# First norm taken as the input lands, one remainder on GpSimd, last taps and last norm regrouped, in a fused Mamba, attention and conformer stack

**Trace summary.** How to read it: one execution, slowest core, us unless ns; L and a number is a source line. 1 busy time by engine, 2 the same in 40 slices (tenths; PEclk the granted TensorE clock), 3 DMA queues, 4 the chain that set the end, 5 groups by cost and what they waited for, 6 DMA issues and landing times.

```text
span 2080.8 us, 23301 instructions
## 1 busy us (share of the span) xinstructions
PE 1983.6 (95%) x9166; PEld 1596.2 (77%) x9166; DVE 1112.6 (53%) x1343; ACT 787.6 (38%) x1010; POOL 170.1 (8%) x120
## 2 busy tenths in 40 slices
PE   5889999999999999799999999899999999999997
PEld 3665678887688887688888888788777888888885
DVE  6774243225544699854555543543365745555434
ACT  4432233235532555462222222453464632222223
POOL 4400000000000345320000000200000100000000
PEclk9978999999999999899999999999899999999998
DMA  9211123221123211212222232222101222222221
GB/s 367 67 41 43 59 81 102 101 81 41 41 101 101 81 61 61 71 62 83 99 101 101 86 116 101 82 81 101 41 1 51 74 89 92 90 101 101 101 101 61
DMA packets 26443, 177.71 MB, mean 85 GB/s; under 512 B 2817, under 2 KB 4993, under 8 KB 5890
## 3 DMA queue, kind: packets, MB, share of 16 engines
q1 hardware_dynamic: 24784, 167.24, 23.4%
q10 hardware_dynamic: 1586, 9.44, 1.1%
HBM read 174.57 MB, written 2.10 MB: 85 GB/s over the span
## 4 chain that ended last, share of the span: by engine, by line
PE 80%; DVE 10%; ACT 5%; issue 3%; POOL 0%; ACTq 0%; DVEq 0%
PE PS L539 21%; PE PS L541 21%; PE PS L540 21%; DVE PS L1974 3%; PE PS L975 2%; PE PS L985 2%; PE PS L605 1%; PE PS L607 1%; PE PS L606 1%; PE PS L793 1%; DVE ADA L1599 1%; PE PS L796 1%; PE PS L846 1%; PE PS L827 1%; ACT X L1364 1%
## 5 line engine op out<-in xcount | busy, mean ns | idle before, releaser
L539 PE MATMUL PS<-H,WH 128*128 128x512 f32 (+1 forms) x1616 | 625.5, 387 | 36.4 <-POOL L L434 14.1
L541 PE MATMUL PS<-H,WL 128*128 128x512 f32 (+1 forms) x1616 | 618.3, 383 | 0.0
L540 PE MATMUL PS<-L,WH 128*128 128x512 f32 (+1 forms) x1616 | 617.9, 382 | 0.0
L1549 DVE TENSOR_TENSOR WL<-RAW,WH 128x2048 fp32r<-128x2048 f32 x137 | 316.7, 2311 | 277.1 <-ACT WH L1015 276.6
L539 PEld LDWEIGHTS PS<-H,WH 128*128 128x128 f32 x1616 | 306.4, 190 | 103.5 <-POOL L L471 13.5
L1015 ACT ACTIVATE WH<-RAW 128x2048 fp32r<-128x2048 f32 x145 | 276.6, 1908 | 214.4 <-PE PS L541 178.4
L541 PEld LDWEIGHTS PS<-H,WL 128*128 128x128 f32 x1616 | 305.9, 189 | 58.7
L540 PEld LDWEIGHTS PS<-L,WH 128*128 128x128 f32 x1616 | 306.1, 189 | 58.1 <-issue 0.7
L434 POOL TENSOR_TENSOR L<-X,H 128x512 fp32r<-128x512 f32 x32 | 45.4, 1430 | 1382.6 <-ACT H L1366 761.7
L1435 ACT ACTIVATE TT<-TT 128x512 f32<-128x512 f32 x44 | 27.8, 632 | 310.4 <-DVE TT L2177 310.4
L539 PE MATMUL PS<-FH,WH 128*128 128x512 f32 (+1 forms) x376 | 142.8, 380 | 0.0
(11 more groups left out here) (327 smaller groups left out, 2700.3 us busy)
## 6 DMA issues: line engine op xcount, KB each, us to landing
RAW<-w SPq DMA_DIRECT2D x148, 1024.0 KB, 4.9
ADA<-w_ada ACTq DMA_DIRECT2D x4, 1024.0 KB, 23.7
ADA<-w_ada SPq DMA_DIRECT2D x4, 1024.0 KB, 23.0
GA<-w_gate SPq DMA_DIRECT2D x1, 4096.0 KB, 12.1
PWR<-w_ple ACTq DMA_DIRECT2D x2, 1024.0 KB, 4.9
out<-X SPq DMA_DIRECT2D x8, 256.0 KB, 2.1
X<-x_t SPq DMA_DIRECT2D x2, 512.0 KB, 6.3
X<-x_t ACTq DMA_DIRECT2D x2, 512.0 KB, 6.8
```

Of the source, the lines that this page charges most:

```text
L539: nc.tensor.matmul(ps, wh, xh, start=start, stop=False, skip_group_check=skip)
L540: nc.tensor.matmul(ps, wh, xl, start=False, stop=False, skip_group_check=skip)
L541: return nc.tensor.matmul(ps, wl, xh, start=False, stop=stop, skip_group_check=skip)
L1549: v.tensor_tensor(WL[:, p], RAW[:, p], WH[:, p].bitcast(F32), ALU.subtract).then_inc(w_lo, 1)
```

**Old kernel.**

| | before |
|---|---|
| time, three runs | 2085.36, 2081.32, 2077.81 us (median 2081.32) |
| profiled execution, its own time / span | 2082.64 us / 2080.8 us |
| TensorE matmul busy | 1983.6 us (95%) |
| VectorE / ScalarE / GpSimd busy | 1112.6 (53%) / 787.6 (38%) / 170.1 us (8%) |
| mean granted TensorE clock | 0.974 |
| rounding of a slot (ScalarE L1015) / remainder (VectorE L1549), mean | 1908 ns / 2311 ns |
| condition row (ADA, 1 MB), issue to landing, median | 23.7 us (ScalarE's queue), 23.0 us (SyncE's) |
| part of X (512 KB), issue to landing, median | 6.8 us, 6.3 us |

**Computes.**

```python
def first_block(...):
    ada = jax.nn.silu(c) @ w_ada + b_ada
    shift, scale, gate = jnp.split(ada, 3, axis=-1)
    h = _rmsnorm(x, norm_w) * (1.0 + scale[:, None, :]) + shift[:, None, :]
    proj = jnp.einsum("bsd,de->bse", h, w_in)      # xbc, q, z, k, v, ... and a few small columns
    y_ssm = _ssd_branch(...)                       # causal conv of 4 taps on xbc, silu, scan, rmsnorm
    y_att = _fox_branch(...)                       # attention with forget gates
    merged = g_ssm * (y_ssm @ w_proj_ssm) + g_att * (y_att @ w_proj_att)
    x = x + gate[:, None, :] * (merged @ w_out)
    return _rmsnorm(x, final_norm_w)

def second_block(x, ...):
    for i in range(2):
        if i == 0:
            mix = conformer_conv(...)   # pw1, a * sigmoid(g), 31-tap depthwise conv, layer norm, silu, pw2
        else:
            mix = stick_breaking_attention(q, k, v) @ b_wo
        x = layer_norm(DN_ALPHA * x + mix, ...)
        ffn = (silu(dwconv3(x @ w_gate)) * (x @ w_up)) @ w_down
        ple = jax.nn.sigmoid(x @ ple_w_gate) * (p @ ple_w_proj)
        x = layer_norm(DN_ALPHA * x + ffn + ple, ...)
    return x
```

**Patch.**

- First norm: the squares go into XN as each pair of X lands, ahead of the copy of the condition row; VectorE adds them to two sums, so two matmuls take the mean instead of four. One over the deviation comes from ScalarE's Ln and Exp instead of Sqrt and VectorE's reciprocal. VectorE takes both of the first two condition rows before the remainders of slots 0 and 1.
- Slots: the remainder of slot 2 is made by GpSimd. ScalarE rounds slots 2 and 3 right after the first H; in the conv stage (xbc) a step splits the slot two ahead instead of one.
- Last taps of the conformer: the result of the last chunk's taps goes to bank 7 instead of 6, and its matmuls wait for VectorE's first tap of that chunk (the last reader of bank 7) instead of the sum of the chunk before, which VectorE makes after its seventh tap.
- Half norms: half 1 of the last pair is added before the scaling of half 0, and its squares come ahead of the first outputs.
- Before q1: the rounding of slot q1+1 moves from ScalarE to VectorE, and its remainder waits for the norm's last low part.
- Last norm: both halves' statistics come first; three of the eight pair-halves are shifted and scaled by GpSimd from copies in SBUF (MR); the outputs are in another order.

```diff
...
@@ -477,6 +480,7 @@
                     first_lo(m - 2)
             first_lo(KC - 2)
             first_lo(KC - 1)
+            weight_lo(2)
             pool.wait_ge(gate_in, 16)
             pool.wait_ge(crow_copy, 1)
...
@@ -501,6 +505,15 @@
             ln_lo("conv", YL, CV, YH)
             for stage in ("pw2", "down0", "wo"):
                 ln_lo(stage, L, X, H)
+
+            for h, p in ((0, 2), (0, 3), (1, 3)):
+                x = pair(X, p, cols(h))
+                pool.wait_ge(mr_ready, h + 1)
+                pool.wait_ge(st_acc, 2 * LN_AFTER["down1"] + 2)
+                own.did(nc.gpsimd.tensor_tensor(x, x, MR[:, h, 0, :].unsqueeze(1).to_broadcast([P, 2, HT]), ALU.subtract))
+                own.settle()
+                nc.gpsimd.tensor_tensor(x, x, MR[:, h, 1, :].unsqueeze(1).to_broadcast([P, 2, HT]),
+                                        ALU.mult).then_inc(pool_lt, 1)
 
         @block.sync
...
@@ -525,10 +538,9 @@
             if n % 2:
                 sp.wait_ge(w_lo, NSLOTS - 2)
                 sp.dma_start(RAW[:, 0], w[NSLOTS - 1]).then_inc(raw_in[0], 16)
-            for h in range(2):
-                for p in range(NP):
-                    sp.wait_ge(out_ready, 2 * (NP * h + p + 1))
-                    sp.dma_start(pair(out, p, cols(h)), pair(X, p, cols(h))).then_inc(out_done, 16)
+            for n, (h, p) in enumerate(((0, 0), (0, 1), (0, 2), (1, 0), (0, 3), (1, 1), (1, 2), (1, 3))):
+                sp.wait_ge(out_ready, 2 * (n + 1))
+                sp.dma_start(pair(out, p, cols(h)), pair(X, p, cols(h))).then_inc(out_done, 16)
             sp.wait_ge(out_done, 16 * KC)
...
             for b in range(2):
                 nc.tensor.matmul(PS[:, 6 + b, :], ONEC[0:1].to_broadcast([1, P]), CROW[0:1, b * T:(b + 1) * T], start=True,
                                  stop=True).then_inc(crow_ps, 1)
-            norm(N_X)
+            for i in range(2):
+                pe.wait_ge(xsq_sum, i + 1)
+                nc.tensor.matmul(NB, MEANC.to_broadcast([P, P]), XN[:, 4 * i, :], start=i == 0,
+                                 stop=i == 1).then_inc(xsq_done, 1)
 
             for k in range(KC):
...
@@ -867,10 +882,12 @@
                 n = PE_LAST if m == KC - 1 else PE_TAPS
                 pe.wait_ge(dg_ready, m + 1)
                 pe.wait_ge(hc_lo, m + 1)
-                if m:
+                if m == KC - 1:
+                    pe.wait_ge(cm_done, 1)
+                elif m:
                     pe.wait_ge(cv_ready, m)
                 for k in range(n):
-                    mm = product(PS[:, 6, :], DG[:, p, 0, k, :], DG[:, p, 1, k, :], HCH[:, p, k:k + T],
+                    mm = product(PS[:, 6 + m // (KC - 1), :], DG[:, p, 0, k, :], DG[:, p, 1, k, :], HCH[:, p, k:k + T],
                                  HCL[:, p, k:k + T], k == 0, k == n - 1)
                 mm.then_inc(cp_ps, 1)
...
@@ -1057,23 +1074,32 @@
             tables("silu_and_others")
             act.wait_ge(c_in, 16)
             a(CROW[0:1], CROW[0:1], ACT.Silu).then_inc(c_ready, 1)
+            for p in range(NP):
+                act.wait_ge(x_in[p], 16)
+                a(pair(XN, p), pair(X, p), ACT.Square).then_inc(xsq_ready, 1)
+            tables("natural_log_exp_and_others")
             act.wait_ge(crow_ps, 2)
             a(CROWS[:], CROWP, ACT.Copy).then_inc(crow_copy, 1)
             act.wait_ge(const_ready, 6)
-            squares(N_X, X, lambda p: act.wait_ge(x_in[p], 16))
+            act.wait_ge(xsq_done, 2)
+            own.did(a(TT[:, 3, :], NB, ACT.Ln, bias=EPS_RMS))
+            own.settle()
+            a(RSTD, TT[:, 3, :], ACT.Exp, scale=-0.5).then_inc(rstd_ready, 1)
             split_hi(Step(0), 1, 0)
+            split_hi(Step(0), 1, 1)
 
             for m in range(KC):
-                if m == 1:
-                    split_hi(Step(0), 1, 1)
+                if m == KC - 1:
+                    act.wait_ge(sw_in, 16)
+                    a(SWH[:], SWR[:], ACT.Copy).then_inc(sw_hi, 1)
                 act.wait_ge(ada_ready, m + 1)
                 act.wait_ge(t_ready, m + 1)
                 a(H[:, m, :], XN[:, m, :], ACT.Identity, bias=ADAV[:, m:m + 1], scale=GX[:, m:m + 1])
                 a(XN[:, m, :], XN[:, m, :], ACT.Identity, bias=ADAV[:, m:m + 1],
                   scale=GX[:, m:m + 1]).then_inc(hi_ready, 1)
-            act.wait_ge(sw_in, 16)
-
-            a(SWH[:], SWR[:], ACT.Copy).then_inc(sw_hi, 1)
+            tables("silu_and_others")
+            split_hi(Step(0), 1, 2)
+            split_hi(Step(0), 1, 3)
 
             def gate_sums(ms):
...
@@ -1082,14 +1108,13 @@
                       accum_out=ADAV[:, 2 * KC + m:2 * KC + m + 1]).then_inc(gate_sum, 1)
 
             def xbc(s, p):
-                if s.first == COUNT["xbc"] - 1:
-                    split_hi(Step(0), 1, SLOT0["q"] + 1)
+                if s.first >= 2:
+                    split_hi(s, 1, SLOT0["xbc"] + 2)
                 gate_sums(range(0, 4) if s.first == 2 else range(4, KC) if s.first == 3 else ())
                 act.wait_ge(bank_free, s.val(1, GROUP0["xbc"] + 1))
                 xc = rows(XC, s.val(2), 2)
                 a(xc, xc, ACT.Silu).then_inc(xc_ready, 1)
-            tables("silu_and_others")
-            slots("xbc", xbc, head=COUNT["xbc"], split_first=False)
+            steps(act, own, COUNT["xbc"], 0, lambda s: xbc(s, s.odd(1, GROUP0["xbc"])), head=COUNT["xbc"])
 
 
...
@@ -1348,6 +1373,8 @@
 
             def ln_std(stage, h):
                 act.wait_ge(lst_ps, 2 * LN_AFTER[stage] + h + 1)
+                if stage == "down1":
+                    own.did(a(MR[:, h, 0, :], PS[:, 4 + h, 0:HT], ACT.Copy))
                 a(VAR[:, h], PS[:, 4 + h, 0:HT], ACT.Square).then_inc(shift_sq, 1)
                 act.wait_ge(var_ready, 2 * SHIFT_OF[stage] + h + 1)
                 if stage == "conv":
@@ -1357,6 +1384,8 @@
                 own.settle()
                 act.wait_ge(first_cen, 2 * SHIFT_OF[stage] + h + 1)
                 a(PS[:, 4 + h, HT:T], VAR[:, h], ACT.Exp, scale=-0.5).then_inc(lstd_ready, 1)
+                if stage == "down1":
+                    a(MR[:, h, 1, :], VAR[:, h], ACT.Exp, scale=-0.5).then_inc(mr_ready, 1)
 
             def ln_out(stage, h, p, g, b):
...
@@ -1457,13 +1486,12 @@
 
             feed_forward(0, "pw2")
             og, ob = (lambda m: col("out_g", m)), (lambda m: col("out_b", m))
+            ln_half_squares("down0", 1)
             ln_out("down0", 0, 0, og, ob)
-            ln_half_squares("down0", 1)
             ln_out("down0", 0, 1, og, ob)
             ln_out("down0", 0, 2, og, ob)
             ln_std("down0", 1)
             ln_out("down0", 0, 3, og, ob)
-            split_hi(Step(0), 1, SLOT0["q1"] + 1)
             for p in range(NP):
                 ln_out("down0", 1, p, og, ob)
...
@@ -1482,6 +1510,7 @@
                             PS[64 * u:64 * u + 64, 2 * p:2 * p + 2, :], ACT.Copy)
                 ins.then_inc(qk_hi, 1)
 
+            act.wait_ge(w_hi, SLOT0["q1"] + 2)
             slots("q1", q1_hi, head=COUNT["q1"], split_first=False)
             slots("k1", k1_hi, head=COUNT["k1"])
...
@@ -1522,19 +1551,24 @@
             feed_forward(1, "wo")
 
             def finished(h, p):
-                act.wait_ge(lt_ready, 2 * NP * LN_AFTER["down1"] + NP * h + p + 1)
+                if p == NP - 1 or (h, p) == (0, NP - 2):
+                    act.wait_ge(pool_lt, 1 if (h, p) == (0, NP - 2) else 2 + h)
+                else:
+                    act.wait_ge(lt_ready, 2 * NP * LN_AFTER["down1"] + (NP - 2) * h + p + 1)
                 for m in (2 * p, 2 * p + 1):
                     a(X[:, m, cols(h)], X[:, m, cols(h)], ACT.Identity, bias=col("out_b", KC + m),
                       scale=col("out_g", KC + m)).then_inc(out_ready, 1)
 
+            ln_half_squares("down1", 1)
             finished(0, 0)
-            ln_half_squares("down1", 1)
             finished(0, 1)
+            ln_std("down1", 1)
             finished(0, 2)
-            ln_std("down1", 1)
+            finished(1, 0)
             finished(0, 3)
-            for p in range(NP):
-                finished(1, p)
+            finished(1, 1)
+            finished(1, 2)
+            finished(1, 3)
 
         @block.vector
...
             v.scalar_tensor_tensor(GXB[:], col("b_ada", KC, KC), 1.0, col("norm_w", 0, KC), ALU.add,
                                    ALU.mult).then_inc(gxb_ready, 1)
-            square_sums(N_X)
-            dve.wait_ge(std_ready, 1)
-            v.reciprocal(RSTD, TT[:, 3, :]).then_inc(rstd_ready, 1)
+            for i in range(2):
+                for p in (2 * i, 2 * i + 1):
+                    dve.wait_ge(xsq_ready, p + 1)
+                    own.did(v.tensor_tensor(XN[:, 2 * p, :], XN[:, 2 * p, :], XN[:, 2 * p + 1, :], ALU.add))
+                own.settle()
+                v.tensor_tensor(XN[:, 4 * i, :], XN[:, 4 * i, :], XN[:, 4 * i + 2, :], ALU.add).then_inc(xsq_sum, 1)
             dve.wait_ge(gxb_ready, 1)
```

(100 more changed lines are left out.)

**Estimate beforehand.** TensorE, busy 95% of the span, was taken as the bound, so only its idle stretches could shrink. Savings of 14 + 3 + 1.5 + 0.3 = 19 us off the median of 2081.3 gave 2063 us, range 2056 to 2070.

**Outcome.** Faster: a run takes 1.2% less time than it did.

The changed kernel took 2057.57 us in the median of four executions (2056.64 to 2060.14), the kernel before beside it 2082.92 us. The ratio is 0.9883, with a 95% interval from 0.9862 to 0.9905: 25.4 us, or 1.2%, faster. The forecast of 2063 us lay 5.4 us above, inside its range.

What follows compares the result with a forecast made beforehand.

Steps and rivals of the forecast that it cites:

- The start: First norm, condition rows and weight slots 0 to 2: earlier deviation and slot 2's remainder on GpSimd save 14 us.
- the third slot's start at 57.5: Slot 2 starts at about 57.5 instead of 71.37, after GpSimd's 4.62 us remainder behind a 1.9 us rounding near 50.
- a first product at about 26: At the start, the condition rows hold the first matmul at about 26 instead of 33.45; slots 0 and 1 end 7 us earlier.
- The last taps: End of the conformer's taps: TensorE's 4.42 us wait for VectorE goes, VectorE's chain becomes the limit; 3 us saved.
- The boundaries: Half norms: half 1's squares come earlier, one 1.9 us rounding leaves ScalarE, while its remainder now waits; 1.5 us saved.
- The end: Last norm: half 1's statistics start about 2.3 us earlier, but ScalarE stays full to about 2078; 0.3 us saved.
- The strongest counter-case: Condition-row transfers and GpSimd's long remainder eat the start, deferred remainders stall later boundaries: about 2084 us; slower given 0.01.

Runs made afterwards that it cites:

- the first changed trace: First of two profiled executions of the unedited changed kernel, span 2054.8 us, set product by product against the profiled execution of the kernel before, 2080.8 us.

**Why the prediction was right in direction and too small in size.**

**Main cause.** The start made the kernel faster. With the whole start put back as it was, and everything else changed, the kernel took 2076.4 us, against 2057.6 us changed and 2082.6 to 2084.1 us before: 18.8 of about 25 us by the medians, 17.7 by the ratios to the kernel before. The first product on the normed input came at 25.5 us instead of 33.4, and the third weight slot's first product at 55.6 instead of 71.4.

**The start, forecast 14 us: right in the main, undersized.** The traces give 17.1 and 18.1 us. The forecast put the third slot's start at 57.5, behind GpSimd's remainder of 4.62 us; it was 55.6. The remainder took 4.65 us, but it began at 50.9 and not at the 52.9 that this forecast leaves: ScalarE's rounding of the slot ran from 48.9. The other miss was the clock: before, the 6.99 us of idle time ahead of that slot left TensorE at a mean granted clock of 0.59 in the four microseconds behind it (products at 0.63 us each, 1.2 GHz); after, with no idle time, it was 1.00 (0.39 us each, 2.4 GHz). That gave 1.3 us more (15.8 us earlier at the slot's first product, 17.1 us twenty products on), and the sum had no term for it.

**What holds the first product.** The forecast said the two condition rows, and a first product at about 26. The time was right, and the chain in part another. VectorE's chain, the second row (which landed at about 19.6 us) and the remainder of the first slot behind it, ended at 24.30. A product needs the rounded input (H, from ScalarE) and its remainder, the low part (from GpSimd), and it waited for GpSimd's first low part, which ended at 25.42. That part had waited for ScalarE: its rounding of the second weight slot stood ahead of the first H and waited 1.30 us for the slot's transfer, until 19.7. The low part then took 2.29 us beside VectorE's remainder, where another of its size took 1.27 us without it. So two transfers that landed almost together held the first product, and the later chain was that of the weight slot. That the forecast's time fits is partly luck.

**Which part of the start does it.** With the first norm alone put back, the third slot started at 64.2 and the kernel took 2064.5 us; so the norm, with the order of the first rows and roundings, gives 8.6 us at that point, and the slot's new handling 7.2. The handling without the norm's change was traced, the norm's change without the handling was not. Within the norm, the early squares together with the new order are the larger part (the two weren't taken apart): with Sqrt and VectorE's reciprocal (3.35 us) back in place of Ln and Exp, the first product came only 1.6 us later and the third slot 2.0 us later. Traces with the same start differ by up to 1.2 us at the first product and by 1.0 us at the third slot, so these figures are good to about 1 us. Within the slot's handling the move to GpSimd gives some 2 us; the rest, the earlier rounding and VectorE's earlier conv step, is read from the traces and not tried by runs.

**GpSimd's speed.** The Trainium skill, in "GPSIMD Engine Reference", section 3.1 "Elementwise — side-by-side cycle accounting", gives 4497 ns for a float32 tensor_tensor of 2048 elements on GpSimd and 2293 ns on VectorE. The trace agrees within 4%: 4.65 us and, on average, 2.33 us. The slower engine was the better one for this slot, because VectorE was in its first conv step until 54.7.

**The last taps, forecast 3 us: right.** The forecast was that TensorE's wait of 4.42 us for VectorE's sum goes and that VectorE's chain becomes the limit. The wait fell to 1.19, and the products behind it no longer ran at the lower clock; at the norm behind the taps TensorE then waited 3.53 us for VectorE instead of 2.30. The next stage came 3.5 us earlier against the stage's own entry. With the old wait put back, this stretch took 29.2 us instead of 25.9, but the median of 2057.9 us doesn't show it.

**The boundaries, forecast 1.5 us in one sum: the terms were wrong.** The forecast gave the rounding of the second weight slot of q1 (a product of the second block, right behind a norm), 1.9 us that leave ScalarE, little weight, as the same outputs were still to be made, and it counted the remainder's later place as a cost. In fact the rounding stood on ScalarE between the outputs of the two halves, and TensorE waited 3.29 us there; and the remainder's later place was a gain. In the kernel before it ran on VectorE (2.28 us) beside GpSimd's low part, which took 2.80 us; with the remainder later, the low part took 1.29 us. So H comes 1.9 us earlier and the low part is 1.5 us shorter. Without these the second half of that slot starts without a wait: 3.8 to 3.9 us. With the rounding on ScalarE and the remainder at its old place again, the wait of 3.28 us returned. Against that, the regrouped half norms lost 0.9 us behind pw2 (the conformer's last product) and 1.0 us behind wo (the output product of the second attention), where nothing else changed; this loss was not foreseen, and its cause wasn't tried by itself. Half of it is one wait at each, of TensorE for GpSimd's low part: 1.05 us instead of 0.56. The net is 1.9 to 2.0 us.

**The end, forecast 0.3 us: 1.0 us.** ScalarE was full to the end, as forecast, but its last twelve outputs took 6.00 us instead of the 6.5 us that 1.09 us a pair makes.

**What the sum left out.** The traces' steps sum to 17.1 + 3.5 + 2.0 + 1.0 = 23.6 us, against a forecast sum of 19; the other 2.4 us between the first changed trace and the one before come mostly from less time at the lower clock in the scan and the attention, which varies between executions of one kernel. The term for the start makes most of the difference. The strongest counter-case, that the transfers and a GpSimd slower than VectorE would eat the start, didn't come about: TensorE has no recorded wait between 30 and 80 us.

**What stays open.** The kernel before ranged from 2073.3 to 2085.6 us, and its mean granted clock with it (0.981 to 0.971). At a clock of 0.977 the kernels differ by 19 us, in the medians by 25. How much of the higher clock after the change is its own effect is not settled.

**What to carry to other kernels.**

Look for what stands on an in-order engine just ahead of the work that the bottleneck waits for: a rounding of 1.9 us between two halves of outputs, with its remainder right behind it, cost TensorE 3.3 us, and the old norm chain with its order of rows, which left the squares until behind a copy and a table load, cost 8.6 us. Look also at what VectorE does beside GpSimd when TensorE waits for GpSimd: the same pattern stands unchanged at the gate product behind pw2's norm, where the low part takes 2.80 us beside a remainder of 2.29 us and TensorE waits 1.05 us for it. Moving that remainder wasn't tried. A preparation step can be worth moving to an engine that takes twice as long for it, if that engine is idle and the fast one is in the chain. When an idle stretch of TensorE goes, add what the products behind it gain if the trace shows them at the lower clock; when a step is taken out of a chain, find the next limit first, as with the reciprocal, whose 3.35 us bought only about 1.6.

**What the runs showed of the hardware.**

A small copy on VectorE depends on what GpSimd does beside it. The two casts that fill SELE (128x512) took 2612 and 2621 ns in the kernel before, beside GpSimd's products, and 415 and 416 ns in the changed kernel, where GpSimd was idle. In the kernel before:

```profile
54.45 7.73 POOL L483 TENSOR_TENSOR GA<-GA,CROWS 128x1024 f32<-128x1024 f32 x3
...
54.76 5.15 DVE L1620 CAST SELE<-SEL 128x512 fp32r<-128x512 f32 x2
...
59.84 1.52 DVE L1634 TENSOR_SCALAR XC<-PS,PAR 128x512 f32<-128x512 f32 x2
```

The remainder of a slot took VectorE 3.56 us beside such products and 2.29 us in a stretch without them. GpSimd pays as well: its low part of 128x512 took 1.27 to 1.29 us alone and 2.29 to 2.80 us beside VectorE's remainder. The Trainium skill, in "SBUF — State Buffer", section "Who interferes with whom", says that an instruction of VectorE with two SBUF inputs contends with a GpSimd instruction that reads SBUF, and that between one of VectorE in a two-port mode and GpSimd, whichever issues first gets the shared port pair for its whole instruction. The casts agree with it: each took about as long as the GpSimd product beside it (2.64 and 2.58 us).

TensorE's clock was at the lower of its two levels (1.2 GHz, against 2.4) behind some waits and not behind others. Behind 6.99 us of idle time at the start, behind 2.50 us with slot 2's remainder on VectorE, and behind 4.45 us with the old taps the next products took 0.63 us each; behind 1.19 us at the new taps they took 0.40 us. The same kernel in two executions had the lower level for a different length in the scan stage (granted 0.5 from 116.5 to 147 us in one, from 114 to 155 us in the other), which made 3.9 us of difference there with no instruction changed.
